# A 31-tap depthwise convolution on TensorE with 32 phases instead of 16, its input spread by VectorE transposes and ScalarE copies instead of DMA

**Trace summary.** How to read it: one execution, slowest core, us unless ns; L and a number is a source line. 1 busy time by engine, 2 the same in 40 slices (tenths; PEclk the granted TensorE clock), 3 DMA queues, 4 the chain that set the end, 5 groups by cost and what they waited for, 6 DMA issues and landing times.

```text
span 2167.4 us, 35582 instructions; the slowest of 8 cores (2162.6 to 2167.4 us)
## 1 busy us (share of the span) xinstructions
PE 2138.9 (99%) x11328; PEld 1088.1 (50%) x11328; DVE 1343.7 (62%) x1934; ACT 697.7 (32%) x1151; POOL 330.5 (15%) x433
## 2 busy tenths in 40 slices
PE   6999999999999999999999999999999999999998
PEld 3555454545454545444445555555555544444443
DVE  5876665656565656543333566666666568888873
ACT  5641111111111111112233233333333454555541
POOL 2410000000000000000001132323233301111112
PEclk9999999999999999999999999999999999999999
DMA  7715230304141200247883465555554386675644
GB/s 214 201 40 107 51 76 20 60 20 77 40 79 40 58 20 22 82 117 233 233 233 120 84 144 124 135 135 123 130 126 124 104 230 170 169 208 175 178 131 141
DMA packets 154698, 258.53 MB, mean 119 GB/s; under 512 B 11697, under 2 KB 114257, under 8 KB 151826
## 3 DMA queue, kind: packets, MB, share of 16 engines
q1 hardware_dynamic: 137842, 186.48, 29.9%
q0 software_dynamic: 16672, 69.77, 15.1%
HBM read 191.94 MB, written 88.24 MB: 129 GB/s over the span
## 4 chain that ended last, share of the span: by engine, by line
PE 96%; DMA 2%; DVE 1%; issue 0%; SPq 0%; ACT 0%; POOL 0%; DVEq 0%; ACTq 0%; POOLq 0%
PE D L353 41%; PE D L402 20%; PE D L372 11%; PE D L480 10%; PE D L440 9%; PE D L420 4%; DMA CVB<-CVd 1%; DMA XS<-xin 1%; PE D L385 1%; PE D L339 1%; DVE ACC L831 0%; PE D L472 0%; DVE CVS L822 0%; DMA CVd<-CVS 0%; ACT SQ L614 0%
## 5 line engine op out<-in xcount | busy, mean ns | idle before, releaser
L353 PE MATMUL D<-HN,WA 128*128 128x512 bf16 (+2 forms) x4608 | 902.1, 358 | 1.4 <-ACT HN L555 1.4
L353 PEld LDWEIGHTS D<-HN,WA 128*128 128x128 bf16 x4608 | 451.0, 98 | 440.6 <-issue 7.2
L402 PE MATMUL D<-HN,WAB 128*128 128x460 bf16 (+4 forms) x2304 | 466.6, 357 | 0.7 <-DVE U L798 0.7
L402 PEld LDWEIGHTS D<-HN,WAB 128*128 128x128 bf16 x2304 | 224.8, 98 | 204.2 <-issue 1.4
L372 PE MATMUL D<-WOA,GT 128*128 128x512 bf16 (+1 forms) x1056 | 233.1, 379 | 0.0
L440 PE MATMUL D<-HN,WZ 128*128 128x512 bf16 x1024 | 226.6, 379 | 1.3 <-ACT SZB L621 1.3
L756 DVE SCALAR_TENSOR_TENSOR AA<-PC,PAR,AA 128x512 f32<-128x512 f32 (+2 forms) x288 | 200.4, 696 | 31.4 <-DVE AA L752 1.8
L747 DVE TENSOR_TENSOR PC<-D,XV 128x512 f32<-128x512 f32 (+2 forms) x144 | 91.5, 636 | 198.3 <-PE D L353 198.2
L798 DVE SCALAR_TENSOR_TENSOR U<-SG,D 128x460 bf16<-128x460 f32 (+3 forms) x144 | 91.0, 632 | 193.1 <-PE D L402 189.3
L1051 POOL TENSOR_TENSOR ACC<-ACC,CVS 128x1024 f32<-128x1024 f32 x64 | 152.5, 2383 | 359.9 <-DVE CVS L822 354.4
L575 ACT ACTIVATE SZA<-D 128x512 f32<-128x512 f32 (+2 forms) x144 | 79.5, 552 | 329.5 <-PE D L353 329.5
(11 more groups left out here) (92 smaller groups left out, 1630.8 us busy)
## 6 DMA issues: line engine op xcount, KB each, us to landing
CVd<-CVS SPq DMA_DIRECT2D x64, 512.0 KB, 3.5
CVB<-CVd SPq DMA_DIRECT2D x128, 256.0 KB, 3.9
UR<-U SPq DMA_DIRECT2D x256, 64.5 KB
XS<-xin SPq DMA_DIRECT2D x32, 512.0 KB, 5.5
XR<-xin SPq DMA_DIRECT2D x32, 512.0 KB, 5.1
H2d<-H SPq DMA_DIRECT2D x32, 512.0 KB, 5.8
OB<-H2d POOLq DMA_DIRECT2D x32, 512.0 KB, 4.4
out<-OB POOLq DMA_DIRECT2D x31, 512.0 KB, 4.6
```

The lines of the kernel that those rows point to most:

```text
L353: ins = e.matmul(bank, lhsT=WA[j % 4][:, wi, kc, :], rhs=HN[:, kc, TOFF[t]:TOFF[t] + TLEN[t]], start=(kc == 0), stop=(kc == KC - 1))
L402: ins = e.matmul(bank, lhsT=WAB[j % 4][:, h, kc, :], rhs=b_view(j, t, HN[:, kc]), start=(kc == 0), stop=(kc == KC - 1))
```

**Timings so far.**

| | before |
|---|---|
| time, median of 2 runs | 2329.67 us (2226.2 to 2433.14) |
| the profiled execution, its own time | 2168.45 us |
| its span, slowest of 8 cores | 2167.4 us (2162.6 to 2167.4) |
| granted TensorE clock | 0.998 to 0.999 |
| TensorE busy | 2138.9 us (99%) |
| VectorE busy | 1343.7 us (62%) |
| ScalarE busy | 697.7 us (32%) |
| GpSimd busy | 330.5 us (15%) |
| TensorE's share of the chain that ended last | 96% |

**Task.**

```python
def mixer_conformer_conv(h, w_in, conv_w, conv_b, ln_g, ln_b, w_out):
    proj = jnp.einsum("btd,de->bte", h, w_in)                 # (B, T, 3*D_INNER)
    ua, ub, z = jnp.split(proj, 3, axis=-1)
    u = ua * jax.nn.sigmoid(ub)                                # GLU
    v = jax.nn.silu(layernorm(causal_dwconv(u, conv_w, conv_b), ln_g, ln_b))
    return jnp.einsum("bte,ed->btd", jax.nn.silu(z) * v, w_out)

def reference(x, meta, norm_g, ...):
    h = jnp.concatenate([meta_b, x], axis=1)                   # 16 meta tokens + 8192
    for i in range(DEPTH):                                     # i = 0: short convolution, i = 1: Conformer
        hn = rmsnorm(h, norm_g[i])
        ...
        h = h + y
    return rmsnorm(h, final_g)[:, N_META:]
```

**Change tried.** PH goes from 16 to 32. A partition then holds one of 32 phases and 4 channels, a block has 32 groups, each needs two shifts instead of three (the halo of 32 is one step), and a row has 128 positions instead of 256. U is turned by VectorE's transpose (32 x 32 blocks inside a band of 32 partitions) into UT with contiguous writes, and ScalarE copies UT into UR, one row per group. The 256 DMAs, and the second UR buffer, are gone. The weight build multiplies a pattern in bf16 (EB) and runs over 2048 elements instead of 1536 a piece; VectorE's eviction of a convolution bank is one instruction instead of two, ScalarE's is four of 128 columns instead of two of 256. The convolutions stand at other tiles of the loop, and those of the last block three z projections later. The stores of the results are four DMAs for each one before, the read-back takes runs of 128 instead of 256 positions, WAB has three buffers instead of four, and the z weights' loads and many SBUF addresses are moved.

```diff
-PH = 16
+PH = 32
+CH = 128 // PH
+GP = 128 // CH
+GU = GP // 8
 NQ = TOK // PH
 QV = OUTT // PH
-NPARW = 4 + 2 + 16
+TP = 512 // QV
+HQ = HALO // PH
+ND = HQ + 1
+NPARW = 4 + 2 + GP
+NWAB = 3
...
+CONV_AT = {3: [0], 4: [1, 2], 5: [3], 6: [4, 5], 7: [6], 8: [7]}
+QUAD_AT = {4: [0], 5: [1], 6: [2], 8: [3]}
+BUILD_AT = {2: 0, 3: 1, 4: 2, 7: 3}
+TURN_AT = {0: [0, 1], 1: [2, 3]}
+TURNQ = [0, 33, 65, 97, NQ]
+SPREAD_AT = {2: [0, 1], 3: [2, 3]}
+CZ = 6
+
+
 def conv_at(j, t):
-    if j == 1:
-        return {6: [0, 1, 2], 7: [3, 4, 5], 8: [6, 7]}.get(t, [])
-    return [t - 1] if j > 1 and t > 0 else []
+    return CONV_AT.get(t, []) if j > 0 else []
 
 
 def quads_at(j, t):
-    if j == 1:
-        return {6: [0], 7: [1, 2], 8: [3]}.get(t, [])
-    return [t // 2 - 1] if j > 1 and t > 0 and t % 2 == 0 else []
-
-
-def phases_at(j, t):
-    if j == 0:
-        return range(PH) if t == NT - 1 else range(0)
-    return range(FLAT[t] // NQ, FLAT[t + 1] // NQ)
+    return QUAD_AT.get(t, []) if j > 0 else []
...
-        CW = [at(f"CW{i}", [16, 3, 128], BF16, 66048 + 12288 * i) for i in range(2)]
-        VT = [at(f"VT{i}", [768], F32, 90624 + 3072 * i) for i in range(2)]
-        WAB = [at(f"WAB{i}", [2, KC, 128], BF16, 98816 + 4096 * i) for i in range(4)]
-        UR = [at(f"UR{i}", [16, NQ], BF16, 115232 + 8256 * i) for i in range(2)]
-        U = [at(f"U{i}", [PH, NQ], BF16, 140000 - 8256 * i) for i in range(2)]
-        CVS = [at(f"CVS{i}", [4, QV], F32, 148256 + 4096 * i) for i in range(4)]
-        SQ = [at(f"SQ{i}", [4, QV], F32, 164640 + 4096 * i) for i in range(2)]
-        SG = [at(f"SG{i}", [512], F32, 172832 + 2048 * i) for i in range(3)]
-        ACC = [at(f"ACC{i}", [4, QV], F32, 178976 + 4096 * i) for i in range(2)]
+        CW = [at(f"CW{i}", [GP, ND, 128], BF16, 66048 + 16384 * i) for i in range(2)]
+        WAB = [at(f"WAB{i}", [2, KC, 128], BF16, 98816 + 4096 * i) for i in range(NWAB)]
+        VT = [at(f"VT{i}", [GP * ND * PH], BF16, 111104 + 4096 * i) for i in range(2)]
+        UR = at("UR", [GP, NQ], BF16, 119296)
+        UT = at("UT", [NQ, GP], BF16, 127552)
+        U = [at(f"U{i}", [PH, NQ], BF16, 135808 + 8256 * i) for i in range(2)]
...
-                if g2 == 0:
-                    e.wait_ge(d_ur[j % 2], 16 * PH * (j // 2 + 1))
+                if g2 % 2 == 0:
+                    e.wait_ge(s_ur, 4 * j + g2 // 2 + 1)
                 if cu == 0:
                     e.wait_ge(s_hn2, NBLK)
                 if g2 % 2 == 0:
                     e.wait_ge(s_cw, 4 * j + g2 // 2 + 1)
                 if cu >= 4:
-                    e.wait_ge(s_cva if cu % 2 == 0 else s_cvd, 2 * ((cu - 4) // 2 + 1))
+                    if cu % 2 == 0:
+                        e.wait_ge(s_cva, GU * ((cu - 4) // 2 + 1))
+                    else:
+                        e.wait_ge(s_cvd, (cu - 4) // 2 + 1)
                 bank = banks[cbank[cu % 4]]
-                for gl in range(2):
-                    g = 2 * g2 + gl
-                    for d in range(3):
-                        ins = e.matmul(bank[:, gl * QV:(gl + 1) * QV], lhsT=CW[j % 2][:, g, d, :], rhs=UR[j % 2][:, g, 2 - d:2 - d + QV],
-                                       start=(d == 0), stop=(d == 2))
+                for gl in range(GU):
+                    g = GU * g2 + gl
+                    for d in range(ND):
+                        ins = e.matmul(bank[:, gl * QV:(gl + 1) * QV], lhsT=CW[j % 2][:, g, d, :], rhs=UR[:, g, HQ - d:HQ - d + QV],
+                                       start=(d == 0), stop=(d == ND - 1))
                 ins.then_inc(s_cv, 1)
...
             for j in range(JC):
                 zproj(0, j)
-                if 3 <= j < 11:
-                    conv(JC - 1, j - 3)
+                if CZ <= j < CZ + 8:
+                    conv(JC - 1, j - CZ)
             for j in range(JC):
                 zproj(1, j)
-                if j == 0:
+                if j == 2:
                     ln_stats()
-                if j == 4:
+                if j == 6:
                     spread_rows()
             for j in range(JC):
                 zproj(2, j)
...
+            def spread_u(j, k):
+                if k == 0:
+                    e.wait_ge(s_ut, 4 * (j + 1))
+                    if j >= 1:
+                        e.wait_ge(s_cv, 8 * j)
+                    else:
+                        for i in range(3):
+                            e.wait_ge(d_h2s[i], 16 * (11 if i else 10))
+                e.activation(out=UR[:, 2 * GU * k:2 * GU * (k + 1), :], in_=UT[:, :, 2 * GU * k:2 * GU * (k + 1)].rearrange("a q g -> a g q"),
+                             func=AF.Copy).then_inc(s_ur, 1)
...
-                if t == 0 and j == 1:
-                    e.wait_ge(d_h2s[2], 16 * 11)
                 if t == 0 and j >= 2:
-                    e.wait_ge(d_ur[j % 2], 16 * PH * (j // 2))
+                    e.wait_ge(s_ut, 4 * (j - 1))
                 e.scalar_tensor_tensor(out=b_view(j, t, U[j % 2][:].rearrange("a p q -> a (p q)")),
                                        in0=b_split(j, SG[u % 3][:, 0:n]), scalar=1.0,
                                        in1=b_split(j, banks[2 * UBANK[u % 2] + 1][:, 0:n]), op0=ALU.add, op1=ALU.mult).then_inc(s_u, 1)
+
+            def turn(j, k):
+                if k == 0:
+                    e.wait_ge(s_u, NT * (j + 1))
+                    if j >= 1:
+                        e.wait_ge(s_ur, 4 * j)
+                    else:
+                        for i in range(3):
+                            e.wait_ge(d_h2s[i], 16 * (11 if i else 10))
+                q0, q1 = TURNQ[k], TURNQ[k + 1]
+                e.transpose(out=UT[:, q0:q1, :],
+                            in_=U[j % 2][:, :, q0:q1].rearrange("a p q -> a q p")).then_inc(s_ut, 1)
 
             def build_cw(j, piece):
                 if piece == 0:
                     e.wait_ge(d_v[j % 2], 16 * (j // 2 + 1))
                     if j >= 2:
                         e.wait_ge(s_cv, 8 * (j - 1))
-                w = CW[j % 2][:, 4 * piece:4 * piece + 4].rearrange("a g d (p c) -> a (g d p) c", c=8)
-                v = VT[j % 2][:, 192 * piece:192 * piece + 192]
-                e.tensor_tensor(out=w, in0=v.unsqueeze(2).to_broadcast([128, 192, 8]),
-                                in1=E8[:].unsqueeze(1).to_broadcast([128, 192, 8]), op=ALU.mult).then_inc(s_cw, 1)
+                n = 2 * GU * ND
+                w = CW[j % 2][:, 2 * GU * piece:2 * GU * (piece + 1)].rearrange("a g d (c p) -> a (g d) c p", c=CH)
+                v = VT[j % 2][:, n * PH * piece:n * PH * (piece + 1)].rearrange("a (n p) -> a n p", p=PH)
+                e.tensor_tensor(out=w, in0=v.unsqueeze(2).to_broadcast([128, n, CH, PH]),
+                                in1=EB[:].rearrange("a (c p) -> a c p", c=CH).unsqueeze(1).to_broadcast([128, n, CH, PH]),
+                                op=ALU.mult).then_inc(s_cw, 1)
 
             def conv_evac(j, g2):
                 cu = 8 * j + g2
                 qd = cu // 2
                 e.wait_ge(s_cv, cu + 1)
                 if qd >= 4:
-                    e.wait_ge(d_cvs[qd % 4], 16 * (qd // 4))
+                    e.wait_ge(d_cvs[qd % 4], 16 * CH * (qd // 4))
                     e.wait_ge(s_sq, qd - 3)
                     e.wait_ge(s_acc1, qd - 3)
-                for gl in range(2):
-                    g = 2 * g2 + gl
-                    e.tensor_scalar(out=CVS[qd % 4][:, g % 4, :], in0=banks[cbank[cu % 4]][:, gl * QV:(gl + 1) * QV], scalar1=0.5,
-                                    scalar2=PARJ[:, j, 6 + g:7 + g], op0=ALU.mult, op1=ALU.add).then_inc(s_cvd, 1)
+                bias = PARJ[:, j, 6 + GU * g2:6 + GU * (g2 + 1)].unsqueeze(2).to_broadcast([128, GU, QV])
+                e.scalar_tensor_tensor(out=CVS[qd % 4][:, GU:2 * GU, :], in0=banks[cbank[cu % 4]].rearrange("a (g q) -> a g q", q=QV), scalar=0.5,
+                                       in1=bias, op0=ALU.mult, op1=ALU.add).then_inc(s_cvd, 1)
...
-                    if t % 2 == 1:
-                        build_cw(j, t // 2)
+                    if j > 0:
+                        for k in TURN_AT.get(t, []):
+                            turn(j - 1, k)
+                    if t in BUILD_AT:
+                        build_cw(j, BUILD_AT[t])
+            for k in range(4):
+                turn(JC - 1, k)
...
-            def move_u(j, p):
-                if p == 0 and j >= 2:
-                    e.wait_ge(s_cv, 8 * (j - 1))
-                if p == 0 and j == 0:
-                    for k in range(3):
-                        e.wait_ge(d_h2s[k], 16 * (11 if k else 10))
-                e.dma_start(out=UR[j % 2][8 * p:8 * p + 8], in_=U[j % 2][:, p, :]).then_inc(d_ur[j % 2], 16)
-
             def store_cv(qd):
                 j, k = divmod(qd, 4)
-                e.wait_ge(s_cva, 2 * (qd + 1))
-                e.wait_ge(s_cvd, 2 * (qd + 1))
-                e.dma_start(out=CVd[j, :, 4 * k:4 * k + 4, :], in_=CVS[qd % 4][:]).then_inc(d_cvs[qd % 4], 16)
```

(154 more changed lines are left out.)

65 lines of the change are left out of this document (29 added, 36 removed).

**Effect.** The kernel now needs 2.6% more time.

| | before | after |
|---|---|---|
| time, median | 2170.61 us (10 runs) | 2249.88 us (13 runs) |
| lowest | 2167.11 us | 2221.82 us |
| ratio after to before | | 1.0259, 95% interval 1.0195 to 1.0323 |
| core 3: span | 2166.4 us | 2220.9 us |
| core 3: mean granted clock | 0.999 | 0.990 |

The account below looks back on a forecast made before the run. TensorE was taken to bound the kernel where the change acts. From 2168.5 us, 27 us of shorter convolutions came off and 3 us for the loop's end went on: 2144 us, range 2128 to 2205.

Parts of the forecast that it names:

- The gain on TensorE: Convolution loop: 64 matmuls of 128 columns take 3.5 us a block, 1.7 us less; 16 blocks give back 27 us.
- The price of transposes and copies: Spreading work, each block: four VectorE transposes at 1.2 us each, four ScalarE copies at about 1.06 us each.
- The price of the weight build: VectorE, four times a block: 2048 elements instead of 1536, from 1.80 to about 2.4 us each.
- VectorE's total: VectorE's work in a channel block: from 20.5 us busy to about 27 us of a 31.5 us block.
- That VectorE's lag would be caught by the second bank pair: After a block's end: VectorE, 4 us against 3.1 us, may lag one tile of 3.1 us and recovers in the next.
- The case named for slower: Transpose or weight build at half rate: VectorE over 33 us, TensorE waits 4 us a block, about 2215 us; slower 0.12.
- The end of the loop: Last convolutions three projections later and read-back in runs half as long: 2 to 4 us off the gain.

**Why the prediction was wrong.**

**The main cause.** The kernel became slower by about 54 us (core 3: 2166.4 to 2220.9 us), where 2144 us was forecast, because the work that spreads the gated product, four VectorE transposes and four ScalarE copies in each channel block, takes 1.6 and 1.85 times as long as I assumed and is heaped on the first tiles of the next block. Each block's convolutions run on TensorE within the nine tiles of the next block, where a tile is two projections of about 3.1 us together. With the spreading work left out the kernel took 2154 us, and with both reads contiguous, the transposes' and the copies', 2148.5 us. With the same slow instructions laid out over tiles 0 to 7 and the convolutions starting two tiles later (the even order) it took 2153.8 us. The slow reads and the heap are both needed for the loss; either one alone is harmless.

**The gain on TensorE: right.** I priced the 64 short convolution matmuls of a block at 0.055 us each, by transposes of the same width in the trace of before, so 3.5 us instead of 5.2 us, a block of 31.5 us, and 27 us in all. Without the spreading work a block took 31.51 us, with TensorE busy all the time.

**The price of transposes and copies: wrong, and the step that failed.** I took 1.2 us for a transpose from the rate of the weight build (1.80 us for 1536 elements), and 1.06 us for a copy from squares of 1024 elements, neither of which reads 2-byte data in steps. They took 1.94 and 1.96 us. With a contiguous read, nothing else changed, a transpose took 1.21 us and a copy 1.06 us, so both estimates would have been right for contiguous 2-byte data; the read in steps of 258 bytes (transpose) or 64 bytes (copy) was the term left out. The Trainium skill, "Advanced Engine Details and Errata", section Memory Cachelines, says that SBUF has lines of 16 bytes and that accesses which go to another line each time pay a penalty, with at least two hits on a line needed to hide it. The runs agree: each step here goes to another line, and the strided reads took 1.6 times as long for the transpose and 1.85 times for the copy. No other step was tried, so the runs don't show that it is the line, and not the step itself, that costs.

**The price of the weight build: wrong the other way.** I scaled 1.80 us by the number of elements to 2.4 us; it took 1.22 us. The change also makes its inputs bf16, so that all operands are 2-byte, and lays them out in runs of 32 instead of 8; I gave neither a price, and no run shows which of the two does it. It saved VectorE 4.7 us a block against my sum, while the transposes cost 3 us more and four sums of squares, 1.60 instead of 1.29 us each, 1.2 us more. So VectorE's total came out at 26 us a block (72% of 36.3 us), near the 27 us that I gave it, by errors that cancel.

**That VectorE's lag would be caught by the second bank pair: wrong.** The projections have two pairs of PSUM banks, so I let VectorE lag one tile, and compared a total, 27 us of work in 31.5 us, and one tile, 4 us of work against 3.1 us. At their real price two transposes, a sum of squares and a gated product make 5.7 us in tile 0, and tile 1 has another 4.4 us, where a tile gives 3.1 us. TensorE then waited up to 1.2 us a block for the gated product, and 2.8 us for the first copy, in tile 3. A block took 36.3 us on average against 33.14 us before. Neither limit alone is the cause: when only the convolutions were moved to one tile later, the waits for the copies fell from 41.6 to 1.6 us, those for the gated product rose from 8.5 to 50.2 us, and the time stayed at 2223.9 us.

**The case named for slower: right in size, wrong in its reason.** I gave 2215 us if the transposes or the weight build ran at half rate, by 4 us of wait a block. A block lost 4.8 us (36.3 against 31.5 us), nearly that, and core 3 took 2220.9 us. But 4 us in 16 blocks on top of 2144 us make 2208 and not 2215 us, and I had put the wait down to VectorE needing more than 33 us a block, which transposes at half rate don't make of my 27 us (4.8 us more is 32 us; only the weight build at half rate would). It was busy for only 72% of the loop, and with 85% in the even order it held nobody up. I gave this outcome too little chance: nothing in the trace of before showed a strided 2-byte read out of SBUF on either engine. It had one out of PSUM that I left out of account, where ScalarE takes the normalised activations in steps of 32 bytes, and there 1024 elements took 1.02 us, no longer than the squares.

**The clock: not in the sum at all.** TensorE's granted clock was 1.00 through the loop before and 0.97 after; after some of the pauses of 2.8 us the next 16 projections took 4.95 instead of 3.27 us. Over the 574 us of the loop, 3% is about 17 us. With the copies at full rate the pauses were at most 1.9 us, the clock stayed at 1.00, and core 3 was done 42 us earlier, where the shorter waits alone give 24 us.

**The end of the loop: right in kind, too small.** I allowed 2 to 4 us for the later convolutions of the last block and the later read-back; the stretch from the z projections to the first output matmul grew from 92.7 to 102.1 us. The largest piece is one wait of 6.2 us (1.3 us before) for ScalarE's SiLU of the z projections, whose program had come to an instruction that needed the read-back. After it the granted clock was 0.50 for some 5 us, and 0.83 over 20 us, which cost about 3 us more. The even order has both the wait (5.4 us) and a clock of 0.83 behind it (the stretch takes 100.7 us), and that is about half of the 10 us between its 2153.8 us and my 2144 us.

**What to carry to other kernels.**

Price a strided operand by a row with the same stride and element size, and if the trace has none, take the doubled price as a case of its own with a real chance. Check a filled engine tile by tile against the lag that its buffers allow, not by its share of the block: against the kernel with this work left out, core 3 took 69 us more with it heaped and 1 us more with it spread out. And before short pauses of TensorE are counted, look at whether the clock falls after them, as a pause of 2.8 us cost up to 1.7 us more.

**What was unexpected in the hardware.**

- A transpose of 1024 2-byte elements a partition takes 1.21 us from contiguous data and 1.94 us from data in steps of 258 bytes; a ScalarE copy of 1032 takes 1.06 us, and 1.96 us in steps of 64 bytes. Writes were contiguous in all four.
- The read of the normalised activations out of PSUM, of 1024 2-byte elements by ScalarE, took 1.02 us before the change and 1.41 us after it. The change doubles its read step from 32 to 64 bytes and halves the length of its contiguous writes from 8 to 4 elements; no run shows which of the two does it. It cost nothing: core 3 began the loop at 1178.2 us before and at 1178.1 us after.
- TensorE's clock fell after some pauses of 2.1 to 2.8 us and not after others of the same length (pauses of 2.76 and 2.77 us, which end at 1406 and 1443 us, with 4.96 and 3.27 us for the next 16 projections), and in the loop it didn't fall after pauses of 1.9 us. What decides between them is open.
- VectorE's weight build, 1.22 us by itself, took 3.40 us where it began 0.04 us after an add on GpSimd; timeline of the even order:

```profile
1395.62 2.36 POOL L1102 TENSOR_TENSOR ACC<-ACC,CVS 128x1024 f32<-128x1024 f32 x1 [1.66 <-ACT CVS L628]
1395.66 3.40 DVE L847 TENSOR_TENSOR CW<-VT,EB 128x2048 bf16<-128x2048 bf16 x1
```

The build ends 1.1 us after the add does, as if it had stood still until then. The Trainium skill, "GPSIMD Engine Reference", section Specifications, says that GpSimd shares its SBUF interfaces with VectorE and that they contend at VectorE instructions with two SBUF inputs. The trace agrees: the build has two, and takes 2.2 us longer.
